# A longer stretch of the seven-slot raw weight ring, and a later load of the residual

**Profile.** One profiled execution on the slowest core, in us unless ns is written; L12 is line 12 of the kernel. 1 busy time (PEld: TensorE's weight loads), 2 busy tenths in 40 slices (PEclk: granted clock), 3 DMA queues, 4 the chain that ended last, 5 costly groups with the idle time before them and its releaser, 6 DMA issues.

```text
span 338.1 us, 5120 instructions; the slowest of 8 cores (335.5 to 338.3 us)
## 1 busy us (share of the span) xinstructions
PE 325.1 (96%) x1969; PEld 289.8 (86%) x1969; DVE 235.0 (69%) x331; ACT 185.6 (55%) x333; POOL 58.4 (17%) x59
## 2 busy tenths in 40 slices
PE   4999999999999999999999999999999999999990
PEld 3799998888888889999999989888888888888890
DVE  1788955399996797188786878988876556655412
ACT  3788665663664562644846465775545453445222
POOL 0000587400000020041174512000000020020300
PEclk9699999999999999999999999999999999999998
DMA  6999985006688465055545433665677765865033
GB/s 168 312 329 316 309 284 169 7 0 240 173 276 248 162 196 161 39 188 134 180 148 165 142 109 126 200 198 205 231 225 233 225 223 190 249 180 193 0 124 124
DMA packets 19768, 62.42 MB, mean 185 GB/s; under 512 B 2720, under 2 KB 3488, under 8 KB 19616
## 3 DMA queue, kind: packets, MB, share of 16 engines
q1 hardware_dynamic: 19312, 61.83, 57.0%
q10 hardware_dynamic: 432, 0.27, 0.3%
HBM read 60.00 MB, written 2.10 MB: 184 GB/s over the span
## 4 chain that ended last, share of the span: by engine, by line
PE 86%; issue 4%; DVE 4%; ACT 2%; DMA 2%; ACTq 0%; POOLq 0%; POOL 0%; DVEq 0%
PE ps L1128 18%; PE ps L1070 17%; PE ps L1071 17%; PE ps L1072 17%; PE ps L1129 9%; DMA xt<-in_x_t 2%; DVE wl L768 2%; PE ps L1215 1%; PE ps L1214 1%; PE ps L1117 1%; PE ps L1228 1%; PE ps L1226 1%; PE ps L1189 1%; PE ps L1120 1%; PE ps L1123 1%
## 5 line engine op out<-in xcount | busy, mean ns | idle before, releaser
L768 DVE TENSOR_TENSOR wl<-raw,wh 128x1024 fp32r<-128x1024 f32 x72 | 94.4, 1319 | 43.2 <-ACT wh L505 43.1
L505 ACT ACTIVATE wh<-raw 128x1024 fp32r<-128x1024 f32 (+1 forms) x76 | 77.6, 1035 | 44.7 <-DMA raw<-in_weights 27.8
L1128 PE MATMUL ps<-act,wh 128*128 128x512 f32 x256 | 90.9, 399 | 0.0
L1129 PE MATMUL ps<-act,wl 128*128 128x256 f32 x256 | 71.8, 280 | 0.0
L1128 PEld LDWEIGHTS ps<-act,wh 128*128 128x128 f32 x256 | 48.2, 188 | 11.1
L1129 PEld LDWEIGHTS ps<-act,wl 128*128 128x128 f32 x256 | 48.4, 189 | 0.0
L1070 PE MATMUL ps<-act,wl 128*128 128x258 f32 (+3 forms) x128 | 36.8, 287 | 0.0
L1071 PE MATMUL ps<-act,wh 128*128 128x258 f32 (+3 forms) x128 | 36.3, 283 | 0.0
L1072 PE MATMUL ps<-act,wh 128*128 128x258 f32 (+3 forms) x128 | 36.2, 283 | 0.0
L1070 PE MATMUL ps<-wh,act 128*128 128x512 f32 (+1 forms) x104 | 35.7, 343 | 0.0
L1071 PE MATMUL ps<-wh,act 128*128 128x512 f32 (+1 forms) x104 | 35.5, 341 | 0.0
(11 more groups left out here) (157 smaller groups left out, 625.4 us busy)
## 6 DMA issues: line engine op xcount, KB each, us to landing
raw<-in_weights SPq DMA_DIRECT2D x88, 512.0 KB, 4.5
h<-in_weights SPq DMA_DIRECT2D x12, 512.0 KB, 11.1
h<-in_x_own SPq DMA_DIRECT2D x4, 512.0 KB, 6.2
out<-h SPq DMA_DIRECT2D x8, 256.0 KB, 3.2
xt<-in_x_t SPq DMA_DIRECT2D x6, 256.0 KB, 13.5
raw<-in_weights SPq DMA_DIRECT2D x4, 256.0 KB, 6.5
halo_t<-in_x_halo_t SPq DMA_DIRECT2D x4, 256.0 KB, 12.3
fg<-in_fgain SPq DMA_DIRECT2D x1, 1024.0 KB, 7.3
```

The costliest lines, as they stand in the source:

```text
L505: return nc.scalar.activation(dst, src, ACT.Copy, scale=scale)
L768: tt(split_slot(n, wl, xw_l), raw_buf(n), split_slot(n, wh, xw_h).bitcast(F32), ALU.subtract).then_inc(w_low, 1)
L1128: mm(ps[:, bank, :], w_h, act[:, k, :, HALO:COLS], start=k == 0, stop=False)
L1129: return mm(ps[:, bank, 0:TOK], w_l, act_h[:, k, HALO:COLS], start=False, stop=k == KT - 1)
```

**Timings so far.**

| | us |
|---|---|
| time, median of 3 runs (lowest to highest) | 341.31 (340.83 to 343.23) |
| the profiled execution's own time | 340.6 |
| its span on the slowest core (core 0) | 338.3 |
| spans of the other cores | 335.5 to 338.1 |
| TensorE busy on core 0, by stretches | 325.03 |
| VectorE, ScalarE, GpSimd busy | 234.57, 185.33, 58.41 |

**Computes.**

```python
h = concat([meta, x])                                   # (2064, 2048)
hn = rms_norm(h) * norm_gain
q, k, v, g_attn, u_pool, g_pool = split(hn @ w_in)      # w_in: 2048 x 4352
a = swa_sink_attention(rope(q), rope(k), v, sinks)      # 64-row chunks, 16 heads of 64
p = multiscale_pool(u_pool, pool_w, pool_scale)         # trailing means, 4 groups
h = h + concat([a * silu(g_attn), p * silu(g_pool)]) @ w_out   # w_out: 2048 x 2048
out = rms_norm(h) * final_norm_gain                     # meta rows dropped
```

**Change tried.** The seven-slot ring serves units 0 to 62 in place of 0 to 20. The four residual transfers are issued behind the weight loads 64, 67, 70 and 73, where they were issued behind 25, 29, 33 and 37. The transfer of `fg` (1 MB) stays behind load 70.

```diff
 RAW_RING, W_RING = 3, 4
 EARLY_RING = 7
-EARLY = 3 * EARLY_RING
+EARLY = 9 * EARLY_RING
 EXTRA = 4
 LAST_SLOTS = W_RING + EXTRA
...
-H_AT = [UNITS // 4 + 4 * i for i in range(2 * TILES)]
+H_AT = [EARLY + 1 + 3 * i for i in range(2 * TILES)]
```

**After the run.** The kernel now needs 1.1% more time.

| | before | changed |
|---|---|---|
| time, median of 6 runs, us | 341.68 (340.48 to 343.23) | 345.27 (343.88 to 346.53) |
| ratio, with its 95% interval | | 1.0106 [1.0083, 1.0129] |
| span of the slowest core in the profiled execution, us | 338.3 (core 0) | 343.3 (core 4) |

The change costs 3.6 us, or 1.1%.

A forecast was written before the change was run, and what follows sets the result against it. TensorE was taken to bound the kernel where the change acts. Of at most 0.95 us idle, 0.3 us was to be gained, with no stall from the moved transfers: 341.0 us, range 339.8 to 342.6 us.

The forecast's parts named there:

- The small gain: TensorE's idle time at 85 to 100 and 140 to 160 us: at most 0.95 us to gain, 0.3 us expected.
- Most of ScalarE's wait for raw weights ahead of `wh`: First of ScalarE's two raw-weight waits, 28.1 us: most removed by the longer lead; hardly any of it reaches TensorE.
- No stall: Around 225 to 265 us: 2 MB more, 9.7 us of transfer over nine units, three units of lead, no TensorE wait.
- A TensorE that is busy for 30.00 of 30 us: Stretch 240 to 270 us: TensorE busy throughout, DMA share 0.69 at 216 GB/s; the added 2 MB expected to fit.
- The way to the other side: Residual and `fg` hold load 71 back 7 us or more; TensorE waits 5 us, 346 us; over 1% slower 0.06.

**Why the prediction was wrong.**

It said 341.0 us, within 339.8 to 342.6 us, with 0.91 for a change of less than 1% either way; 345.27 us was measured, 1.1% slower.

The cause. The change moves 2 MB of residual from a stretch in which weights are split well ahead into the start of the output projection. There 0.5 MB of it and the 1 MB of `fg` stand just ahead of weight load 71 in one queue. That load lands in up to 11.2 us instead of up to 8.6 us, TensorE waits up to 1.9 us for it, and the output projection (from the first to the last product that reads `wh` and `mix_h`) takes up to 87.1 us instead of 84.4 us. With the residual moved alone and the seven-slot ring as before, the kernel took 344.05 us (ratio 1.0063 [1.0021, 1.0105]), with up to 12.0 us for the load. With `fg` issued ahead of the residual, the changed kernel was level with the kernel before, at 341.9 us (ratio 1.0011 [0.9987, 1.0034]).

- **The small gain, 0.3 us out of two idle stretches of TensorE.** No gain is shown. The 0.42 us at 85 to 100 us is gone on core 0 and the 0.5 us at 140 to 160 us isn't, but both were waits for VectorE (for `qhl` and `mixed`) and not for weights, and six of the eight cores of the kernel before didn't have the first at all. With the longer ring ended at unit 41 and the residual behind it, the time was that of before (1.0009 [0.9985, 1.0033]).
- **Most of ScalarE's wait for raw weights ahead of `wh`, 28.1 us, was to go.** Wrong: it fell to 23.1 us. In the kernel before, 14.3 us of it comes after 232 us, with the units of the output projection, where half of the units go to `wh` too; between 70 and 232 us the wait did fall, from 13.1 to 2.2 us, and after 232 us it rose to 19.2 us. The line's total hid a stage that the change makes worse.
- **No stall, since 9.7 us of added transfer is "spread over nine units of which TensorE needs 4 to 5 us each", with "a lead of three units".** This is the step that failed, in the pace and in the spread. The pace: 4 to 5 us is what the listed durations of twelve products add up to, 0.37 us each. These overlap: from start to start it is 0.23 us, so a unit of the output projection takes 2.7 us. From unit 64 to unit 73 TensorE took 25.8 us in the kernel before, and not 36 to 45 us. The Trainium skill has a reason on its page Perfetto Trace Analysis, section Tensor Engine Instruction (MATMUL, LD_WEIGHTS): the end of a TensorE instruction in a profile is estimated, not observed. The trace agrees that it can't be added up, with 0.39 us listed against 0.23 us of spacing. The spread: 1.5 MB stands ahead of one load. In the changed kernel 11.6 to 12.6 us passed from the issue of load 71 until TensorE was through with unit 70; with 2.3 us for the splitting, the load could take 9.3 to 10.3 us. On four cores it took 10.8 to 11.2 us where 9.3 to 9.4 us was the limit, and TensorE waited for the difference, 1.5 to 1.9 us; on the others it kept within its limit. That three units of 4 to 5 us come near those 11.6 to 12.6 us is luck: the units are shorter, but over four of them lie between the issue and the use.
- **A TensorE that is busy for 30.00 of 30 us was taken for one with room.** Busy time doesn't tell how much room there is. The low part of the last unit was ready 71.1 to 72.3 us into the output projection, and 74.5 us was the latest at which nothing was lost: 2 us. With three raw slots the supply is only a little faster than TensorE (2.4 against 2.7 us a unit), so a few microseconds lost at its start aren't made up by its end. With the residual kept away from load 71 but not from the stage, the kernel took 344.75 us, and in the output projection the loss then lay in the last column; with a fourth raw slot added to that kernel, 342.1 us. The same slot added to the changed kernel left 344.4 us: the wait for unit 71 stayed.
- **The way to the other side** was named rightly, with its place: the residual and `fg` hold load 71 back until the lead is used up, 346 us. Its sizes were too large: load 71 landed up to 4.1 us later than in the kernel before on a core (11.2 against 7.1 us) and the output projection lost up to 2.8 us, where it had 7 us or more and 5 us. It was given a chance of 0.06; at the pace of 4 to 5 us a unit such a stall looks unlikely, but the text doesn't work the chance out.

Left open: why the core of a pair (0 and 1, 2 and 3, and so on) that is later at the output projection is the one that loses more, in all four pairs. In the changed kernel the output projection of the later core of each pair took 86.9, 86.2, 86.2 and 87.1 us, that of the other 84.4, 84.4, 85.6 and 84.9 us; it wasn't tried. Nor is it shown which parts of the 3.6 us come from the output projection in each execution: only one of each kernel was traced, and in that of the changed kernel 3.3 us of the slowest core's time arose before this stage.

**What to carry to other kernels.**

Take an engine's pace from start to start of its instructions, never from the sum of listed durations, and set the lead of a ring against the landing time of the load that has the most bytes ahead of it. Before moving a transfer, find for each stage how late its last input may come and how late it does come; a stage in which an engine is 100% busy had 2 us to spare here. Two large transfers that are each harmless can be a stall when they stand together in one queue, and if the slots of a ring set the rate (slots over landing plus use), what is lost there is not regained.

**What the runs showed of the hardware.**

A stall can cost more than its length. In the kernel with the residual at 64, 67, 73 and 76, core 4's TensorE stood for 3.30 us, and the granted clock was then 0.51, the lower of its two levels (1.2 of 2.4 GHz), for the next 3.3 us (stretches of core 4; busy time and number of instructions for TensorE, its weight loads, VectorE, ScalarE and GpSimd, then the granted clock, the DMA share and GB/s):

```profile
313.40:316.70 3.30, 0.03 (x1) 0.00 (x0) 1.23 (x2) 2.11 (x2) 0.00 (x0) 1.00 0.52 173
316.70:320.00 3.30, 3.27 (x8) 2.63 (x9) 2.45 (x2) 1.06 (x1) 0.00 (x0) 0.51 0.44 159
320.00:321.00 1.00, 1.00 (x6) 0.82 (x5) 0.00 (x0) 0.90 (x1) 0.00 (x0) 0.91 0.00 0
```

Products started 0.43 us apart instead of 0.23 us, eight of them, so 1.6 us came on top of the wait. On core 5 of the same kernel a wait of 2.26 us was followed by the lower level too:

```profile
317.40:320.80 3.40, 3.40 (x9) 2.65 (x8) 2.45 (x2) 1.11 (x2) 0.00 (x0) 0.50 0.46 154
```

The length of the wait alone doesn't tell whether it comes. In the changed kernel the granted clock of core 6 was 1.00 from 246 to 254 us, around a wait of 1.90 us, while behind a wait of 1.80 us at 17 us, on core 2 of the kernel whose seven-slot ring ends at unit 41, it was 0.50 from 18.1 to 21.5 us.
